# Products of constants on the tensor engine at the start and in the router of a two-layer trunk

**Profile.** The page is one execution under the profiler, slowest core; times in us unless marked ns, Lnnn a source line. Parts: engine busy times, 40 slices in busy tenths (PEclk is TensorE's granted clock), DMA queues, the critical chain, the costliest instruction groups (busy, mean ns, idle before and its releaser), DMA issues.

```text
span 1126.5 us, 15778 instructions
## 1 busy us (share of the span) xinstructions
PE 1071.0 (95%) x5632; PEld 910.6 (81%) x5632; DVE 839.0 (74%) x1178; ACT 646.7 (57%) x904; POOL 29.1 (3%) x76
## 2 busy tenths in 40 slices
PE   5999999999999999999899979999999999999997
PEld 5888777889999998888687857878787878788885
DVE  4579888654545447578998566888888888889895
ACT  4667545443534336556545446576767666667764
POOL 6000000030000000000000000000000000000000
PEclk9999989999999999999999979999999999999999
DMA  9554435665455455445345464989898989898981
GB/s 273 168 168 150 150 131 179 213 201 187 150 187 183 171 183 169 149 150 175 124 151 188 160 211 160 331 286 351 284 353 283 352 286 352 285 354 285 348 291 56
DMA packets 125325, 248.64 MB, mean 221 GB/s; under 512 B 4913, under 2 KB 50035, under 8 KB 125281
## 3 DMA queue, kind: packets, MB, share of 16 engines
q1 hardware_dynamic: 123136, 243.02, 62.7%
q0 software_dynamic: 2144, 5.03, 1.8%
HBM read 246.99 MB, written 1.05 MB: 220 GB/s over the span
## 4 chain that ended last, share of the span: by engine, by line
PE 74%; DVE 18%; ACT 5%; issue 2%; DMA 1%; ACTq 0%; DVEq 0%; POOL 0%; POOLq 0%
PE bank L348 22%; PE bank L350 21%; PE bank L349 21%; DVE wlo L336 7%; ACT whi L329 3%; PE bank L898 2%; PE bank L897 2%; PE bank L957 1%; DVE dacc L1561 1%; DVE h L1356 1%; PE bank L611 1%; DVE x L1354 1%; DVE h L1493 1%; DMA gain<-in_attn_norm 1%; DVE hTl L1335 1%
## 5 line engine op out<-in xcount | busy, mean ns | idle before, releaser
L336 DVE TENSOR_TENSOR wlo<-ring,whi 128x1024 fp32r<-128x1024 f32 (+3 forms) x506 | 541.7, 1123 | 111.4 <-ACT whi L329 110.5
L329 ACT CAST whi<-ring 128x1024 fp32r<-128x1024 f32 (+3 forms) x506 | 457.1, 972 | 29.0 <-PE bank L350 18.6
L348 PE MATMUL bank<-whi,hTh 128*128 128x256 f32 (+3 forms) x768 | 261.4, 340 | 4.4 <-DVE wlo L336 3.2
L350 PE MATMUL bank<-whi,hTl 128*128 128x256 f32 (+3 forms) x768 | 257.0, 335 | 0.0
L349 PE MATMUL bank<-wlo,hTh 128*128 128x256 f32 (+3 forms) x768 | 257.0, 335 | 0.0
L348 PEld LDWEIGHTS bank<-whi,hTh 128*128 128x128 f32 x768 | 146.5, 191 | 18.4 <-DVE hTl L1335 5.2
L350 PEld LDWEIGHTS bank<-whi,hTl 128*128 128x128 f32 x768 | 146.5, 191 | 12.7
L349 PEld LDWEIGHTS bank<-wlo,hTh 128*128 128x128 f32 x768 | 146.6, 191 | 12.5 <-issue 0.5
L348 PE MATMUL bank<-whi,xgh 128*128 128x512 f32 (+1 forms) x384 | 149.3, 389 | 5.7 <-DVE wlo L336 2.9
L349 PE MATMUL bank<-wlo,xgh 128*128 128x512 f32 (+1 forms) x384 | 144.8, 377 | 0.0
L350 PE MATMUL bank<-whi,xgl 128*128 128x512 f32 (+1 forms) x384 | 144.8, 377 | 0.0
(11 more groups left out here) (305 smaller groups left out, 1111.1 us busy)
## 6 DMA issues: line engine op xcount, KB each, us to landing
ring<-in_w_in SPq DMA_DIRECT2D x40, 1024.0 KB, 5.2
ring<-in_moe_w_down SPq DMA_DIRECT2D x40, 1024.0 KB, 6.1
ring<-in_moe_w_gate SPq DMA_DIRECT2D x32, 1024.0 KB, 7.6
ring<-in_moe_w_up SPq DMA_DIRECT2D x32, 1024.0 KB, 7.6
ring<-in_moe_w_gate SPq DMA_DIRECT2D x16, 768.0 KB, 6.5
ring<-in_moe_w_up SPq DMA_DIRECT2D x16, 768.0 KB, 4.5
ring<-in_ffn_w_gate SPq DMA_DIRECT2D x11, 1024.0 KB, 5.2
ring<-in_ffn_w_up SPq DMA_DIRECT2D x11, 1024.0 KB, 5.3
```

The costliest lines, as they stand in the source:

```text
L329: nc.scalar.copy(whi[pc.part(hf)][:, 0:n], pc.raw[:, hf * n:(hf + 1) * n]).then_inc(hi_done, 1)
L336: nc.vector.tensor_tensor(wlo[q][:, 0:n], pc.raw[:, hf * n:(hf + 1) * n], whi[q][:, 0:n].bitcast(F32), ALU.subtract).then_inc(lo_done, 1)
L348: nc.tensor.matmul(o, sh, wh, start=start, stop=False)
L350: return nc.tensor.matmul(o, sl, wh, start=False, stop=stop)
```

**Starting point.**

- median of 3 runs: 1128.7 us (1127.05 to 1130.99)
- the profiled execution: 1128.23 us, span 1126.5 us
- mean granted clock: 0.986
- tensor engine busy, weight loads: 1071.0 us (95%), 910.6 us (81%)
- VectorE, ScalarE busy: 839.0 us (74%), 646.7 us (57%)
- HBM traffic: 248.64 MB, 221 GB/s mean

**Reference program.**

```python
def reference(x, ...):
    for l in range(DEPTH):
        h = rmsnorm(x, attn_norm[l])
        x = x + hybrid_mixer(h, positions, w_in[l], ...)
        h = rmsnorm(x, ffn_norm[l])
        i = l // 2
        if l % 2 == 0:
            x = x + swiglu(h, ffn_w_gate[i], ffn_w_up[i], ffn_w_down[i])
        else:
            x = x + moe_swiglu(h, moe_router[i], moe_router_b[i], moe_w_gate[i], moe_w_up[i], moe_w_down[i])
    return x
...
def moe_swiglu(h, w_router, b_router, w_gate, w_up, w_down):
...
    logits = (xt @ w_router).astype(jnp.float32) + b_router.astype(jnp.float32)
    top_logit, top_e = lax.top_k(logits, TOP_K)
    top_w = jax.nn.softmax(top_logit, axis=-1)
...
```

**Modification.** A helper `idle_products(n)` issues n products of the constants `ident` and `upper` (128x128, plain fp32) into bank 3, with no wait and no semaphore. Nothing reads their result. It is called 12 times over before the first transposes of h and 10 after them; in the router 7 ahead of the logits, 10 between the logits and the ranks, 9 behind the ranks; and 6 between the gather and the first expert pass.

```diff
         @block.tensor
         def _(pe):
+            def idle_products(n):
+                for _ in range(n):
+                    nc.tensor.matmul(bank[3][:, 0:P], ident[:, :], upper[:, :], start=True, stop=True)
+
...
             def router():
+                idle_products(7)
                 pe.wait_ge(hT_lo, 16)
                 pe.wait_ge(wr_lo, 1)
...
                 last.then_inc(lgT_mm, 1)
 
+                idle_products(10)
                 pe.wait_ge(member_ready, 1)
...
                 nc.tensor.matmul(bank[6][:, 16:24], ones[:, :], mem[1], start=False, stop=True).then_inc(rank_mm, 1)
+                idle_products(9)
...
             pe.wait_ge(const_ready, 1)
+            idle_products(12)
             transposed_h(0)
+            idle_products(10)
             mixer(0)
             transposed_h(1)
             ffn()
...
             transposed_h(3)
             router()
             gather(0)
+            idle_products(6)
             expert_pass(0)
```

**Outcome.** Run time stayed within half a per cent, down by 0.36%.

The change makes the kernel faster by 0.36%: ratio 0.9964 with a 95% interval of 0.9954 to 0.9973. The median over 12 runs is 1126.14 us (1122.6 to 1130.24) beside 1130.51 us (1127.05 to 1131.49) of the kernel before in the same series, a difference of 4.4 us. The profiled execution took 1123.73 us; its span is 1122.0 us beside 1126.5 us. The mean granted clock of an execution rose too, from 0.981 to 0.986 over 19 executions of the kernel before to 0.988 to 0.995 over the 12 of the change.

The account below looks back on a forecast made before the run. Where the change acts, the tensor engine at half its clock was taken to set the pace. The terms 1.1 + 0.35 + 2 + 1.2 - 0.4 = 4.3 us of gain led to 1124.2 us, range 1119.8 to 1128.6 us.

Parts of the forecast that it names:

- Logits: Router logits, begun at 657.43 us: would end 1.4 us sooner, but the vector engine is busy until 662.3 us; 0.35 us counted.
- The rank products: Rank products in the router: gain nothing, as the vector engine is busy until after they end.
- Gather: Router gather, 32 products at 0.50 of the clock: gains up to 3.4 us; 2 counted, as the clock may fall midway.
- First expert products: First 7 products of the expert pass, at half clock from 677.95 to 681.1 us: gain 1.4 us, 1.2 counted.
- Start: Kernel start, 5.1 us of half-clock work: up to 2.3 us to win, half counted (1.1 us) because about 2 us stay idle.
- the overrun: The 12 products at the start, at half clock, end after the first h is ready at 10.29 us; 0.4 us deducted.
- The shift carries to the end: After the changed stretches: the tensor engine stays the bound, so the 4.3 us sum carries to the end of the kernel.
- The danger that the prediction named: In the short pauses: the clock does not rise, half-clock products overrun each by 1 to 2 us, about 1133 us; slower 0.05.

**Why the prediction was right, and where it was not.**

The forecast was 1124.2 us, 4.5 us off a kernel of 1128.7 us, with a chance of 0.66 for faster; its own terms add up to 4.25 us. Measured were 4.4 us between the medians (1130.51 and 1126.14 us, both higher than the forecast's by about 2 us), ratio 0.9964 (0.9954 to 0.9973), so between 0.27% and 0.46%. That the size came out so near is in part luck: the term of the start gave little or nothing, and the gather could give more than was counted.

**The main cause of the gain** is that the tensor engine runs at full instead of half clock through the router's logits, the gather of the first expert's rows and the first expert products. In the profiles this stage fell from 32.60 to 27.42 us, the clock in the gather (670 to 673 us) rose from 0.50 to 1.00, and with the router's products alone, none at the start, the kernel had the whole gain: ratio 0.9954 (0.9941 to 0.9966). With these cut from 128 columns to 8 the tensor engine was as occupied in the pauses, the gather ran at half clock, and the kernel was slower than before: ratio 1.0028 (1.0017 to 1.0040). The mean granted clock of every execution, profiled or not, goes the same way: 0.981 to 0.986 before, 0.988 to 0.995 with the change, 0.990 to 0.993 with the router's products alone, 0.978 to 0.984 with the 8 columns. In a second trace with an unchanged router the gather was at half clock as well. So it is the clock, and neither the filling of the pause nor a change in the order of the work.

**Logits: 1.4 us sooner on the tensor engine, 0.35 us counted.** Right. From the first transposes to the router's first vector operation it took 10.60 us before and 10.18 us after, 0.42 us less; the vector engine is busy with expert weights until then. The rank products gained nothing for the path, as foreseen, since the vector engine rescales rows meanwhile.

**Gather: 3.4 us possible, 2 counted because the clock may fall midway.** The reason was seen; the size is that of neither profile. In the profile of the full change the clock did not fall, the gather took 3.6 us instead of 6.9 us, and 3.29 us were saved up to the start of the expert pass. In the profile with the router's products alone it fell at the 19th of 32 products, the gather took 5.1 us, 0.85 us were saved, and this was the longest of that kernel's five runs (1127.01 us beside a median of 1124.69 us). How often the clock falls there was not counted. The Trainium skill, in TensorE: Matmul & The Clock Gate, section "The HAM clock gate", has the array throttled by default and released by activity that is looked at on a beat of its own, not one that begins with the kernel; the traces agree with it, as the same code of the gather kept the clock in one and lost it after 18 products in the other; that this is what moved the fall is not shown.

**First expert products: 1.4 us possible, 1.2 counted.** Right, though nothing was said for the deduction; from the first product of the pass to its eighth on the low weights it took 6.69 us before and 5.24 us after, 1.45 us less, and 5.75 us in the profile where the clock fell in the gather, 0.94 us less.

**Start: half of 2.3 us, less 0.4 us for the overrun, 0.7 us net.** The mechanism of this term failed, though its size was too small to move the sum far. Two parts of it held: the 12 products did begin at half clock and end after the first h was there, 0.4 us late; and behind a pause of 2.24 us after the next ten the clock fell, 0.7 us into the projection. But the overrun cost nothing, as the transposes behind it ran at twice the rate and ScalarE came to them 0.34 us later than before with h itself 0.39 us later; and the win was not carried on. With the products at the start alone, in an execution in which the clock stayed up all through the first projection, the tensor engine waited 1.83 us for the next weights and went on only 0.24 us earlier than in the kernel before; 12 us later it was 0.12 us ahead. The assumption that failed is that the tensor engine stays the bound behind the faster products. ScalarE, which splits the weights, came to the third piece only at 24.1 to 24.8 us, behind table loads, sines and cosines, and then waited 2.8 to 3.5 us for the landing of the fourth, in the profiles of the kernel before, of the full change and of the start's products alone. That fourth piece is split from somewhere between 28.9 and 30.7 us on, in traces without the products at the start as much as in those with them. The start's products alone gave a ratio of 0.9994 (0.9985 to 1.0003). Whether the start is worth the 0.7 us of the forecast or nothing is left open by that interval; the full change and the router's products alone (0.9964 and 0.9954) differ by less than their intervals too.

**The shift carries to the end** held for the router: 5.18 us were won from the first transposes of the last h to the first expert products, 4.5 us in the span, and the difference had been lost ahead of the router. The clock fell once near 612 us in the trace after, which cost 1.57 us, and not in the trace before, in code that the change doesn't touch and behind the same pause of 1.99 us. A fall near 145 us was 0.86 us cheaper in the trace after; so the two profiles differ by such luck too. Falls of this kind are a likely part of the spread of the runs, which is wider than the gain (1122.6 to 1130.24 us); the shortest had a mean clock of 0.995 and the longest one of 0.988. That they explain all of it was not shown.

**The danger that the prediction named**, products at half clock that overrun their pauses (about 1133 us), did not happen to the change, but is real: the version with 8 columns ended at 1133.7 us, with nine products in 3.99 us where the pause was 2.21 us. With 128 columns and only the products behind the ranks and behind the gather the overrun came too (nine in 4.19 us), yet the clock rose two products into the gather and the kernel still had a ratio of 0.9963 (0.9949 to 0.9978).

**What to carry to other kernels.**

Look for stretches where the tensor engine is on the path, busy and at half clock behind short pauses (here 7 us of a gather and 3 us of wide products); the clock row of the page and the distance between the starts of equal products show them. Filling the pause with products as wide as the ones measured was worth up to half of that stretch here (3.3 of 6.9 us in the gather), where nothing else, such as a weight transfer or another engine's queue, ended last right behind it. Size the filling by the pause at full clock, and price it at half clock too: here nine products took 2.25 us at full and 4.19 us at half, for a pause of 2.21 us.

**What the runs showed of the hardware.**

- That the engine has work was not enough to hold the clock here. 14 instructions of 8 columns took 1.63 us and 14 of 128 columns 1.73 us in the first pause of the router, both with a weight load each. In the second batch the clock fell to 0.50 with the narrow ones and stayed there through the whole gather; with the wide ones it stayed at 1.00 up to the gather.
- The gather (a weight load of 128 columns for each product of 128) ran 7 us at half clock without bringing it back, and once lost it midway from full. The wide fp32 products, with a new load each too, brought it up by the end of the 12 at the start, and, where only they and six more behind the gather were issued in the router, nine behind the ranks had brought it up by the third product of the gather.
- The pause alone did not decide. Behind the same pause of 1.99 us near 610 us the stretch from 612 to 616 us ran at 0.59 in the trace after and at 1.00 in the one before. Behind the pause of 1.75 us ahead of the logits, with nothing in it, the first products lasted 0.38 to 0.41 us in the kernel before and 0.28 us in the one with products only behind the ranks and the gather, which fell to half clock 0.6 us later.
- The profile's clock column can be wrong ahead of the first change that it records: it says 1.00 from 17 to 22 us in the kernel before, where products of 352 columns start 0.29 us apart; at full clock they start 0.16 us apart. The durations decide there.
